# Hybrid diffusion layer on eight cores: half of an adaLN product moves from VectorE to TensorE

## The edit

The slices are loaded in the other order: `sc2, gt2` (slices 0 to 7 of the ring) before `gt1, sh2` (8 to 15). The first eight are summed by TensorE: in `sum_last(k)` four matmuls of 32 weight columns by 512 columns put their 4 x 512 sums into four column groups of one PSUM bank, with the bias row added by four more ahead of the first. One such set stands behind each of the four key tiles and each of the first four value tiles. ScalarE copies the bank out, and `gate_rows` 4 to 7 spread its rows 0, 32, 64 and 96. The other eight are still summed by VectorE, all of them before the attention. A slice from 4 to 11 is loaded when TensorE has summed the slice four before it, one from 12 to 15 when VectorE has. The gate rows move ahead of the last mixes on TensorE, and on VectorE ahead of the reads of the out-projection.

```diff
             def load_mod(m):
-                half, k = divmod(m, KD)
+                k = m % KD
                 if m < ADAS:
                     sp.wait_ge(ada_mm, m + 1)
+                elif m < KD + ADAS:
+                    sp.wait_ge(last_mm, m - ADAS + 1)
                 else:
-                    sp.wait_ge(macc_done, m - ADAS + 1)
-                c0 = (2 + 2 * half) * D
+                    sp.wait_ge(macc_done, m - ADAS - KD + 1)
+                c0 = (4 if m < KD else 2) * D
...
             load_tile(19)
-            for m in range(ADAS, EARLY + ADAS):
+            for m in range(ADAS, 2 * KD):
                 load_mod(m)
...
-            for m in range(EARLY + ADAS, NADA):
-                load_mod(m)
             sp.dma_start(wq[0], io["wq_t"][0]).then_inc(wq_in[0], 16)
...
+            def sum_last(k):
+                out = bank(SUM_BANK)
+                if k == 0:
+                    pe.wait_ge(brow_in, 16)
+                    for j in range(4):
+                        nc.tensor.matmul(out[32 * j:32 * j + 32, :], ident[:, 0:32],
+                                         macc[:, 2 + j // 2, (j % 2) * HALF:(j % 2 + 1) * HALF], start=True, stop=False)
+                pe.wait_ge(ada_in[k % ADAS], 16 * (k // ADAS + 1))
+                for j in range(4):
+                    last = nc.tensor.matmul(out[32 * j:32 * j + 32, :], silu_c[:, k, :],
+                                            ada[:, k % ADAS, j * HALF:(j + 1) * HALF], start=False, stop=(k == KD - 1))
+                last.then_inc(last_mm, 1)
...
                 project(number[("k", c, 0)], 2, i, KEY_HALF)
+                sum_last(SUM_AFTER[number[("k", c, KEY_HALF)]])
...
                 project_v(t)
+                sum_last(SUM_AFTER_V[t])
...
                 if m == MODB // 2:
-                    pe.wait_ge(macc_done, NADA)
+                    pe.wait_ge(last_out, 1)
...
-            for m in range(2):
+            for m in range(3):
                 gate_rows(m)
...
             turn_probs(7)
+            for m in range(3, 6):
+                gate_rows(m)
             for k in range(2, CC):
                 for h in range(NH):
                     mix(k, h)
             outputs(3)
+            for m in range(6, MODB):
+                gate_rows(m)
             for k in range(CC, KD):
                 for h in range(NH):
                     last = mix(k, h)
             last.then_inc(y_mm, 1)
-            for m in range(NH, MODB):
-                gate_rows(m)
...
             conv_deviation()
+            act.wait_ge(last_mm, KD)
+            nc.scalar.copy(last_rows, bank(SUM_BANK)).then_inc(last_out, 1)
...
-            for m in range(MODS_BEFORE_CENTRED, EARLY):
+            for m in range(MODS_BEFORE_CENTRED, KD):
                 add_mod(m)
...
-                if g >= 2:
-                    add_mod(EARLY + g - 2)
-            add_mod(EARLY + PAIRS - 1)
-            for m in range(2):
+                if g == PAIRS - 1:
+                    for m in range(3):
+                        gate_row(m)
+            for m in range(3, MODB):
                 gate_row(m)
-            for m in range(EARLY + PAIRS, NADA):
-                add_mod(m)
```

More of the change, by code:

```diff
@@ L220, in build @@
         att = conv_reg.take(CA, OWN)
+        last_rows = conv_sq.rearrange("p c n -> p (c n)")
         conv_std = sb("conv_std", OWN)
@@ L294, in build @@
         F_BANKS = 5
+        SUM_BANK = 6
         Q_BANKS = [0, 1]
@@ L304, in build @@
         ada_mm = sem("ada_mm")
+        last_mm = sem("last_mm")
+        last_out = sem("last_out")
         silu_done = sem("silu_done")
@@ L446, in build @@
         MODS_BEFORE_CENTRED = 2
-        NADA = 2 * KD
-        EARLY = KD + 1
+        SUM_AFTER = {9: 0, 11: 1, 13: 2, 15: 3}
+        SUM_AFTER_V = {0: 4, 1: 5, 2: 6, 3: 7}
         MODB = 8
@@ L634, in gate_rows @@
                     pe.wait_ge(gate_read, m - len(GATE_BANKS) + 1)
-                nc.tensor.matmul(bank(GATE_BANKS[m % len(GATE_BANKS)]), ones[:],
-                                 macc[:, m // 2, (m % 2) * HALF:(m % 2 + 1) * HALF],
+                if m < MODB // 2:
+                    weights, sums_ = ones[:], macc[:, m // 2, (m % 2) * HALF:(m % 2 + 1) * HALF]
+                else:
+                    r = 32 * (m - MODB // 2)
+                    weights, sums_ = ones[r:r + 1, :], last_rows[r:r + 1, :]
+                nc.tensor.matmul(bank(GATE_BANKS[m % len(GATE_BANKS)]), weights, sums_,
                                  start=True, stop=True).then_inc(gate_mm, 1)
@@ L1021, in gather @@
                 if n == 0:
-                    pool.wait_ge(macc_done, NADA)
+                    pool.wait_ge(macc_done, KD)
                 if n == PAIR_BUFS - 1:
@@ L1101, in add_mod @@
             def add_mod(m):
-                half, k = divmod(m, KD)
                 if m == 0:
                     v.wait_ge(brow_in, 16)
-                if k >= 1:
+                else:
                     v.wait_ge(macc_done, m)
-                v.wait_ge(ada_in[m % ADAS], 16 * (m // ADAS + 1))
-                sums_ = macc[:, 2 * half:2 * half + 2].rearrange("p a n -> p (a n)")
-                nc.vector.scalar_tensor_tensor(sums_, ada[:, m % ADAS], silu_c[:, k, 0:1], sums_, ALU.mult,
+                v.wait_ge(ada_in[m % ADAS], 16 * ((KD + m) // ADAS + 1))
+                sums_ = macc[:, 0:2].rearrange("p a n -> p (a n)")
+                nc.vector.scalar_tensor_tensor(sums_, ada[:, m % ADAS], silu_c[:, m, 0:1], sums_, ALU.mult,
                                                ALU.add).then_inc(macc_done, 1)
@@ L1227, in inverse @@
                 c.then_wait(v, nc.vector.reciprocal(rstd[:, at_:at_ + 1], std[:, at_:at_ + 1]))
-            for m in range(2, 4):
-                gate_row(m)
             v.wait_ge(gate_read, NH)
@@ L1241, in _ @@
                                            ALU.add).then_inc(x2_done, 1)
-            for m in range(4, 6):
-                gate_row(m)
             v.wait_ge(gate_read, 6)
@@ L1253, in _ @@
                                                ALU.add).then_inc(h2_done, 1)
-            for m in range(6, MODB):
-                gate_row(m)
             v.wait_ge(h2T_mm, 2)
```

## What the kernel has to compute

```python
mod_lat = jax.nn.silu(c) @ w_ada[layer] + b_ada[layer]
sh1, sc1, gt1, sh2, sc2, gt2 = jnp.split(mod_lat[:, None, :], N_MOD, axis=-1)
h_lat = rms_norm(x_lat, g_pre_mix[layer]) * (1.0 + sc1) + sh1
y_lat, y_ctx = token_mixer(h_lat, h_ctx, ...)   # in-projection, conv group, neighbourhood attention, out-projection
x_lat = x_lat + gt1 * rms_norm(y_lat, g_post_mix[layer])
h_lat = rms_norm(x_lat, g_pre_ffn[layer]) * (1.0 + sc2) + sh2
f_lat = peer_ffn(h_lat, ...)                    # top 16 of 128 x 128 experts per head, 8 heads, gathered rows
x_lat = x_lat + gt2 * rms_norm(f_lat, g_post_ffn[layer])
```

## The kernel as it stood

| what | us |
|---|---|
| time, median of three (lowest to highest) | 638.99 (638.96 to 640.0) |
| profiled execution, its own time | 638.19 |
| span of its slowest core (all cores 630.1 to 636.4) | 636.4 |
| busy: PE / DVE / ACT / POOL | 469.4 / 373.4 / 168.7 / 125.4 |
| first expert gather on the chain of waits, start | 216.42 |

### One profiled run, no edit

One profiled execution on the slowest core, in us unless ns is written; L12 is line 12 of the kernel. 1 busy time (PEld: TensorE's weight loads), 2 busy tenths in 40 slices (PEclk: granted clock), 3 DMA queues, 4 the chain that ended last, 5 costly groups with the idle time before them and its releaser, 6 DMA issues.

```text
span 636.4 us, 5902 instructions; the slowest of 8 cores (630.1 to 636.4 us)
## 1 busy us (share of the span) xinstructions
PE 469.4 (74%) x1844; PEld 233.1 (37%) x1844; DVE 373.4 (59%) x991; ACT 168.7 (27%) x397; POOL 125.4 (20%) x139
## 2 busy tenths in 40 slices
PE   2468899997997567686777688588767756767655
PEld 0038655654554543242333334234322222222222
DVE  0059899986887865555545655555555553444342
ACT  1168442225413211311311311221221131111112
POOL 2000000000000332323323232323232232222200
PEclk9997999999999978889889898979898898898987
DMA  8994978496969899999999999999999999999980
GB/s 235 340 309 118 313 265 267 145 299 229 343 213 316 289 315 336 339 341 342 326 331 342 342 338 344 330 332 339 341 346 343 328 334 324 334 346 340 342 306 34
DMA packets 30433, 192.46 MB, mean 302 GB/s; under 512 B 3329, under 2 KB 3585, under 8 KB 9793
## 3 DMA queue, kind: packets, MB, share of 16 engines
q0 software_dynamic: 18432, 134.23, 62.2%
q1 hardware_dynamic: 11970, 57.86, 27.8%
HBM read 191.55 MB, written 0.52 MB: 302 GB/s over the span
## 4 chain that ended last, share of the span: by engine, by line
DMA 57%; DVE 17%; PE 15%; issue 6%; ACT 2%; SPq 2%; POOL 0%; DVEq 0%
DMA ada_reg<-in_peer_uv,idx 24%; DMA wide_reg<-in_peer_uv,idx 19%; PE ps L776 9%; DMA macc<-in_peer_uv,idx 7%; DMA wide_reg<-in_w_in_t 5%; DVE conv_reg L1124 5%; DVE macc L1110 4%; PE ps L576 2%; DMA ada_reg<-in_w_ada 2%; DVE wide_reg L1051 2%; DVE wide_reg L1073 1%; PE ps L663 1%; SPq L468 1%; SPq L476 1%; DVE slab_reg L1051 1%
## 5 line engine op out<-in xcount | busy, mean ns | idle before, releaser
L1424 DVE CUSTOM_DVE_ANT_0 wide_reg<-wide_reg,ps 128x1024 f32<-128x1024 f32 x63 | 76.9, 1221 | 95.6 <-DMA wide_reg<-in_peer_uv,idx 95.6
L1027 POOL DMA_INDIRECT ada_reg<-in_peer_uv,idx x52 | 49.0, 943 | 323.1 <-DVE idx L1364 211.5
L1424 DVE CUSTOM_DVE_ANT_0 wide_reg<-ada_reg,ps 128x1024 f32<-128x1024 f32 x52 | 63.5, 1221 | 74.4 <-DMA ada_reg<-in_peer_uv,idx 74.4
L776 PE MATMUL ps<-wide_reg 128*128 128x512 f32 x132 | 66.3, 645 | 27.4 <-ACT wide_reg L972 27.4
L776 PE MATMUL ps<-ada_reg,conv_reg 128*128 128x512 f32 x112 | 64.0, 727 | 27.8 <-ACT conv_reg L972 27.8
L1027 POOL DMA_INDIRECT wide_reg<-in_peer_uv,idx x63 | 59.3, 942 | 113.2 <-PE ps L776 111.9
L776 PE MATMUL ps<-wide_reg,conv_reg 128*128 128x512 f32 x120 | 61.5, 658 | 17.8 <-ACT conv_reg L972 17.8
L776 PE MATMUL ps<-ada_reg,wide_reg 128*128 128x512 f32 x96 | 49.4, 662 | 21.1 <-ACT wide_reg L972 21.1
L576 PE MATMUL ps<-wide_reg 128*128 128x158 bf16 (+2 forms) x480 | 56.8, 281 | 5.8 <-DVE wide_reg L1073 4.2
L776 PEld LDWEIGHTS ps<-wide_reg 128*128 128x128 f32 x132 | 26.7, 210 | 67.8 <-ACT wide_reg L972 37.3
L978 ACT ACTIVATE conv_reg<-conv_reg 128x2 f32<-128x2 f32 x64 | 13.0, 203 | 143.5 <-DVE conv_reg L1424 143.5
(11 more groups left out here) (186 smaller groups left out, 547.1 us busy)
## 6 DMA issues: line engine op xcount, KB each, us to landing
ada_reg<-in_w_ada SPq DMA_DIRECT2D x20, 1024.0 KB, 8.8
wide_reg<-in_w_in_t SPq DMA_DIRECT2D x20, 512.0 KB, 6.8
wide_reg<-in_w_out SPq DMA_DIRECT2D x4, 1024.0 KB, 14.3
qkv_reg<-in_wq_t SPq DMA_DIRECT2D x4, 1024.0 KB, 26.4
slab_reg<-in_xs SPq DMA_DIRECT2D x6, 512.0 KB, 22.4
qkv_reg<-in_w_ada SPq DMA_DIRECT2D x3, 1024.0 KB, 22.0
slab_reg<-in_wq_t SPq DMA_DIRECT2D x3, 1024.0 KB, 16.9
slab_reg<-in_bias SPq DMA_DIRECT2D x5, 288.0 KB, 8.2
```

The source lines that it names most:

```text
L776: last = nc.tensor.matmul(bank(F_BANKS + h), diag[n % DIAGS], uv_buf[n % PAIR_BUFS][:, D + h * HALF:D + (h + 1) * HALF], start=(n == 0), s ...
L1027: pool.indirect_dma_start(uv_buf[n % PAIR_BUFS], None, io["peer_uv"], bass.IndirectOffsetOnAxis(ap=idx[:, n:n + 1], axis=0)).then_inc(uv_i ...
L1424: nc.vector.tensor_tensor_reduce(prod, uv_buf[n % PAIR_BUFS][:, 0:D], banks(Y_BANKS), 1.0, 0.0, ALU.mult, ALU.add, dots[:, n:n + 1]).then_ ...
```

## Timing with the edit

The kernel now needs 3.5% more time.

The changed kernel takes 661.91 us as the median of four runs (659.68 to 663.02), against 638.99 before: the ratio to the kernel before on the same chip is 1.0352, with a 95% interval of 1.033 to 1.0375. That is 22 to 23 us more. Two slow runs are left out throughout, one of the kernel before (659.09 us) and one of the kernel with four of the sums inside the attention (679.63 us, with one die at a granted clock of 0.84 to 0.88).

A forecast was written before the change was run, and what follows sets the result against it. VectorE's wait for late slices was to delay the attention, and the DMA-bound expert stage to pass that shift on fully. Plus 18 before the attention and about plus 1 behind its start made plus 19: 658 us, range 648 to 666.

The forecast's parts named there:

- The strong rival: Ahead of the attention: slices arrive so fast that sums finish by about 148 us; 5 us back, 635 us; faster 3%.
- The main path: Ahead of the attention: VectorE needs slice 15, not slice 8; attention starts near 164 instead of 145.6 us, plus 18.
- two terms beside it: Scores moved from 139.4 to about 148 us, alone costing little; and about plus 1 after the attention's start.
- The size of a set: On TensorE, before the scores: four column-group matmuls side by side take about 0.95 us, against 1.94 at the kernel's start.
- alone would cost little: First scores on TensorE: nine added sets move them from 139.4 to about 148 us, by itself at little cost.
- the plus 1 behind the start of the attention: Attention to last mixes: TensorE about 4 us later for six more gate rows, against some 3 saved; about plus 1.
- The prediction's own two terms for this part: Around the last mixes: about 4 us later for six gate rows ahead of them, some 3 us saved.
- hardly a gain from the sums taken out of the attention: Inside the attention: seven sums removed; three, 7.12 us, ran mostly beside the last mixes, so little was on the path.
- a full pass to the end: Expert stage at the end: it moves at the DMA's rate, so a shift of its start counts fully.

## Review

### Why the prediction was right, and where it was wrong

**The outcome was right.** 658 us were predicted with a range of 648 to 666, and 661.91 were measured. The strong rival (slices so fast that the kernel gains, 635 us) did not come about. The main path was right, and two terms beside it were too small: they are told below.

**The main cause: VectorE's eight sums, all ahead of the attention, wait for slices that come late.** With those sums reading rows that lie ready, while all slices were still loaded, the changed kernel took 648.87 us instead of 661.91: 13.0 us less, or 11.5 by the ratios to the kernel before on the same chip. With four of the eight sums moved behind the attention's start it took 653.22 us. In the changed kernel VectorE idled 25.2 us for slices of `w_ada` between 115 and 180 us, its last sum ended at 164.2 us, and the attention started at 165.7 instead of 145.6 us. The prediction traced this through the ring of four buffers: VectorE's first four slices are issued only when TensorE's set on the slice four before is done. It had the last four of those sets end at 117, 125, 133 and 141 us; they ended at 118.9, 126.5, 135.1 and 142.7. It had VectorE's fourth slice land at 146 (149.1), the last at 160 (161.7), the attention start at 164 (165.7). The chain of work that ended last passes through just these: the fourth slice, 6.3 us from issue to landing, its sum, the last slice, 10.1 us, and its sum.

**The ring's release and the DMA's rate both make the slices late.** VectorE's first and longest wait (10.97 us) fell in a stretch with full DMA engines (a share of 0.99 to 1.00 from 103 to 128 us). From 128 to 143 us their share was 0.35 to 0.46, since the next slices were issued only at 135.1 and 142.7 us, as TensorE's sets ended: that is the release, and VectorE waited 4.95 and 5.76 us for these two. With sets and loads moved earlier the ratio to the kernel before fell from 1.0352 to 1.0207, but the last sum still ended at 159.8 us, as the DMA engines were then full, at 323 to 334 GB/s from 112 to 144 us. How the 11.5 to 13 us divide between the two was not measured.

**The size of a set was nearly right.** The prediction put the four matmuls in column groups at 0.95 us, though the trace of before had such a set at 1.94 us behind idle time. In the busy stretch they took 0.89 to 1.0 us from start to start, about as much as one matmul of 512 columns (0.89, as 8 took 7.13 us); by all that TensorE was later at the first scores, each cost 1.08 us, so nine cost 9.75 us where the prediction had 8.6. The Trainium skill, "TensorE: Matmul & The Clock Gate", "Part 3: Packing small matmuls — row/col tiling", says that matmuls in different column groups run at the same time in the array; the trace agrees, as four took little longer than one.

**Wrong: that the later scores "alone would cost little".** The kernel before with nine such sets added at the same places, and nothing else, took 648.34 against 637.89 us: 10.4 us, where the whole change costs 22 to 23. In its trace the second scores come 9.05 us later, and the first turns and queries of the expert layer take another 2.0 us more at a lower granted clock. The prediction had the sets move the scores by 8.6 us and priced that, by itself, at little. It looked at the first scores, which were done at 141 us and waited for VectorE until 145.6. It left out that TensorE does another value tile of 5.35 us before the second scores, and that before the change it waited there only 1.67 us, from 146.4 to 148.0. So what is put on TensorE ahead of that point is on the path from 1.67 us on. The total was right all the same, since the prediction's ends of the sets, on which the slices hang, held the sets' time. But it put the whole loss down to the slices, so it would have promised too much for a repair of the slices alone: with the waits for them gone, 11.0 us of loss stayed.

**Too small: the plus 1 behind the start of the attention.** From there to the first gather the change added 4.4 us (24.5 against 20.05). The prediction's own two terms for this part came out: it had the last mixes about 4 us later for the gate rows ahead of them and some 3 us saved behind them, and the trace has 3.2 (from the first turn of the attention to the last mix) and 3.1. What it lacked is a term for the clock. 2.8 us are the second scores and the value tile behind them at a granted clock of 0.50 and then 0.81, behind an idle time of TensorE of 10.9 us. 1.6 us are the first turns and queries of the expert layer at 0.68, behind 5.9 us of idling. Whether that idling did it is open: the kernel before with the sets alone had 0.50 and 0.66 there behind pauses of only 1.97 and 1.60 us, where the kernel before, with the same pauses, kept 1.00. The moved gate rows made no difference that the intervals show: with them put back the changed kernel took 660.91 us.

**Right: hardly a gain from the sums taken out of the attention, and a full pass to the end.** The stretch from the first turn to the last mix grew by 3.2 us while the six gate rows put into it take 3.9 us, so the sums taken out of that part gave at most 0.7 us. From the first gather to the end it was 418.7 us, against 420.0, with the DMA engines busy for 90% or more of every slice of the page but the first and the last two, so the shift of its start went through to the end but for 1.3 us.

**Left open.** With the waits of VectorE's sums gone and the sets on slices cut from 512 to 16 columns, the changed kernel took 652.5 us against 644.15 for the kernel before on the same chip: 8.4 us or 1.3% stayed. The trace shows 5.45 us of it as TensorE's wait for the fifth slice that it sums, issued behind the bias tiles, and 1.2 us as a query tile at a granted clock of 0.50 behind that wait. With the full sets the same wait is only 0.75 us, so the two causes named above overlap with this one, and their two amounts are not a split of the loss. That nothing would be left with this wait gone too was not tried.

### What to carry to other kernels

When work moves from one engine to another, ask for each consumer that is left what must now have arrived before it starts, and who sets its buffer free: here the engine that lost half of its work became later, since the other half came through a ring behind the first. And measure the slack of the engine that gets the work at each of its next waits, not at the first: 1.67 us at the second scores, not the 4.5 us behind the first, was all that TensorE had. Here a reordering of loads helped only until the DMA engines were full.

### What the runs showed of the hardware

- TensorE's clock fell even behind short pauses, but not behind each. Behind 10.9 us of idling the granted clock was 0.50 (1.2 GHz) for the next 3.2 us; behind 5.9 us it was 0.68 over the next 7.2 us; with four sums inside the attention a pause of 2.26 us was followed by 0.58 over 4.1 us. With the nine sets alone added to the kernel before, two pauses of 1.97 and 1.60 us were followed by 0.50 over 1.8 us and 0.66 over 5.5 us; the kernel before had pauses of the same length there, and 1.00 behind them. The Trainium skill, "TensorE: Matmul & The Clock Gate", "Why this matters for your kernels", warns that idle gaps between matmul bursts cost throughput; the trace agrees that they can.
- A set of four matmuls in column groups, of 512 f32 columns each, had 1.06 us from first start to last end in a busy TensorE, and 1.94 us at the start of the kernel, where TensorE had idled, though the granted clock of that stretch is recorded as 1.00.
